# Transposes in place of identity products for half of the 64x64 turns in a triangular solve

## The chip, the cores and the metric

The kernel runs on one core of a Trainium2 chip. The metric is the device time of one execution in microseconds (us). A core has TensorE (PE; its weight loads are shown apart as PEld), VectorE (DVE), ScalarE (ACT), GpSimd (POOL) and SyncE (SP, which issues DMAs here). TensorE is an array of 128 by 128 cells. It reads its operands from on-chip memory with 128 partitions and writes to a second one, PSUM (`ps`), of eight banks. All data is 32-bit floating point.

## The reference

Three blocks run one after the other on 256 tokens with 1024 channels. The first mixes retention with a gated recurrence. The second has block attention, convolution, pooling and a feed-forward part. The third has two layers with feed-forward parts, cross attention, a spatial gate and, in layer 0, an RWKV mixer. The change is inside the RWKV mixer of layer 0. Cut to what matters:

```python
def rwkv7_time_mix(h, mu, w_rkv, ...):
    # r, k, v, decay, gate g, kk (k normalised per head) and b_h = kk * a_h from projections of h
    def step(state, inp):
        r_t, w_t, k_t, v_t, kk_t, b_t = inp
        sa = jnp.einsum('bhij,bhj->bhi', state, -kk_t)
        state = (state * w_t[:, :, None, :] + sa[..., None] * b_t[:, :, None, :]
                 + v_t[..., :, None] * k_t[:, :, None, :])
        y = jnp.einsum('bhij,bhj->bhi', state, r_t)
        return state, y
    _, ys = lax.scan(step, s0, xs)          # 256 steps, 16 heads, state 64 x 64 per head
    # normalised per head, scaled, plus a bonus term, gated
    return (y * g) @ w_o
```

The kernel computes it in chunks of 64 time steps. Inside a chunk the steps depend on each other through a triangular 64x64 matrix, and the kernel needs its inverse for each head and chunk: 16 heads times 4 chunks are 64 matrices.

## The kernel before, in words

The program is written by hand, engine by engine; the order on each engine is the order of the code, and engines wait for each other on named counters. For TensorE the mixer is the function `rw_tensor`. Its inner stretch is the inversion of the 64 matrices. They are named by (b, n, e, cc): `b` a block of two heads, `e` the head in it, `n` and `cc` the chunk (2n + cc). `problems(g)` lists the 16 matrices of group g, four groups in all, with `cc` as the innermost loop. Each matrix is a 64x64 tile, and `half(cc)` puts it on partitions 0 to 63 for cc = 0 and on 64 to 127 for cc = 1, for the operands and for the output alike. So with cc = 0 a product uses the quadrant of the array with rows 0 to 63 and columns 0 to 63, with cc = 1 the one with rows and columns 64 to 127.

The inversion is done in levels. First the current inverses (`V.inv`) are turned: each 64x64 tile is transposed into PSUM by a product with the identity (`turn`, L1857 to 1861), and ScalarE copies the result out (L2071), which gives `invt`. Next TensorE forms `low^T inv` (L1876), VectorE masks it (L2214), TensorE multiplies by the turned inverse (L1884), and VectorE subtracts that from the inverse (L2219). There are levels 1 to 5 of this. A turn stands ahead of each of the levels 1 to 5, so five in all, of 4 groups x 16 = 64 tiles. After the first turn comes one further stage of 64 products (L1868), and after level 5 comes L1896 with two products per matrix. Each group adds to a counter with its last instruction, whose cc is 1.

Other places that the rows name: L1811 forms matrices beforehand, with products whose row half goes by `e` and whose column half goes by `cc`, and L1905 comes after L1896 with rows by `cc` and columns by `e`, so that both use all four quadrants; L1805 is a product on the full array; L1779, L1828, L1834 and L1841 are transposes of 128x128 tiles on the full array; L1790 and L1791 are products with 64 rows each, the first on partitions 0 to 63, the second on 64 to 127. In the cross attention (`xattn_tensor`) L1460 are transposes of 128x128, L1449 and L1470 products of 256 columns.

Of the kernel before, what the change touches and what calls it, by code (L numbers as in the profile page):

```python
# [1650 lines left out]
def rw_views(c):  # L1651
    W = c.work
    tab = c.table[:, :, :].rearrange("p a b -> p (a b)")

    def blocks(flat):
        return flat.rearrange("p (b x) -> p b x", x=T)

    class V:
        bonus = c.pad[:, :, 0:T]
        lora1 = c.table[:, :, 0:288]  # L1660
        lora_wa = c.t1[:, :, :].rearrange("p a b -> p (a b)")
        lora_g = c.hid[:, :, :].rearrange("p a b -> p (a b)")
        lora_gt = c.th[:, :, :].rearrange("p a b -> p (a b)")[0:32, :]
        grow = [c.hid[:, i, :].rearrange("p (b x) -> p b x", x=T) for i in range(2)]
        vt, kt, bt, at = blocks(tab[:, 1024:3072]), c.xn, W[3], c.sq
        low, inv = W[2], W[6]
        invt_parts = (blocks(c.hid[:, :, :].rearrange("p a b -> p (a b)")), blocks(tab[:, 0:1024]))
        zed_parts = tuple(blocks(t[:, :, :].rearrange("p a b -> p (a b)")) for t in (c.th, c.t1))
        gk = gv = x1 = W[1]
        rk, rb, a1, mt, rt = W[0], W[4], c.sq, W[2], W[7]  # L1670
        state = [t.rearrange("p (b i) -> p b i", b=8) for t in (c.th[:, 0, :], c.th[:, 1, :], c.t1[:, 0, :])]
        pend = c.small[:, 160:192].rearrange("p (b n) -> p b n", b=8)
        neg_ka = c.small[:, 192:200]
    return V


def rw_invt(V, b):
    return V.invt_parts[b // 4][:, b % 4, :]


def rw_zed(V, b):
    return V.zed_parts[b // 4][:, b % 4, :]


def half(e):
    return slice(64 * e, 64 * e + 64)


def slot(n, e):

    return slice(128 * n + 64 * e, 128 * n + 64 * e + 64)


def in_bank(b, n, e):

    return slice(256 * (b % 2) + 128 * n + 64 * e, 256 * (b % 2) + 128 * n + 64 * e + 64)


def chunk(ch):
    return slice(64 * ch, 64 * ch + 64)  # L1700


def problems(g):

    return [(b, n, e, cc) for b in (2 * g, 2 * g + 1) for n in range(2) for e in range(2) for cc in range(2)]
# [31 lines left out]
def post_bank(g):  # L1737

    return (4, 6, 0, 2)[g]


def rw_tensor(c, pe):
    S, nc, W, V, mm = c.S, c.nc, c.work, rw_views(c), c.nc.tensor.matmul
    tr = nc.tensor.transpose
# [3 lines left out]
    for i, name in enumerate(("rw_r", "rw_k", "rw_v")):  # L1748
        n0, q0 = PLAN[name]
        for u in range(4):  # L1750
# [4 lines left out]
            if i == 2 and u == 1:  # L1755

                pe.wait_ge(S["rw_kk_sq"], 1)
                for b in range(KB):
                    ins = mm(c.ps[:, 4 + b // 2, (b % 2) * T:(b % 2) * T + T], c.c("sum_h"), c.xn[:, b, :],
                             start=True, stop=True)  # L1760
# [8 lines left out]
    for out, cols in ((c.ps[:, 5, 0:T], (128, 256)), (c.ps[0:32, 6, 0:T], (256, 288))):  # L1769
        for k in range(KB):  # L1770
            ins = mm(out, V.lora1[:, k, cols[0]:cols[1]], W[6][:, k, :], start=k == 0, stop=k == KB - 1)
# [4 lines left out]
    for g in range(4):  # L1776
        for b in (2 * g, 2 * g + 1):
            for n in range(2):
                ins = tr(c.ps[:, g, in_bank(b, n, 0).start:in_bank(b, n, 1).stop], W[2][:, b, n * P:n * P + P], ident)  # L1779
# [18 lines left out]
    for p in range(4):  # L1798
# [5 lines left out]
        for b in two:  # L1804
            ins = mm(c.ps[:, 0, (b % 2) * T:(b % 2) * T + T], c.c("sum_h"), W[6][:, b, :], start=True, stop=True)  # L1805
# [3 lines left out]
        for b, n, e, cc in every:  # L1809
            ch = 2 * n + cc  # L1810
            ins = mm(c.ps[half(cc), 1 + e, 128 * (b % 2) + 64 * n:128 * (b % 2) + 64 * n + 64],  # L1811
                     W[0][half(e), b, chunk(ch)], W[4][half(e), b, chunk(ch)], start=True, stop=True)
# [6 lines left out]
        for b, n, e, cc in every:  # L1819
            ch = 2 * n + cc  # L1820
            out = c.ps[half(cc), 3 + e, 256 * (b % 2) + 128 * n:256 * (b % 2) + 128 * n + 128]
            ins = mm(out.rearrange("p (a t) -> p a t", a=2), W[4][half(e), b, chunk(ch)],
                     c.big[half(e), 0:8:7, b, chunk(ch)], start=True, stop=True)
        ins.then_inc(S["rw_pair"], 1)

        for b in two:
            for n in range(2):
                ins = tr(c.ps[:, 5, in_bank(b, n, 0).start:in_bank(b, n, 1).stop], W[4][:, b, n * P:n * P + P], ident)  # L1828
# [3 lines left out]
        for b in two:  # L1832
            for n in range(2):
                ins = tr(c.ps[:, 0, in_bank(b, n, 0).start:in_bank(b, n, 1).stop], W[0][:, b, n * P:n * P + P], ident)  # L1834
# [4 lines left out]
        for b in two:  # L1839
            for n in range(2):  # L1840
                ins = tr(c.ps[:, 5, in_bank(b, n, 0).start:in_bank(b, n, 1).stop], W[1][:, b, n * P:n * P + P], ident)  # L1841
# [4 lines left out]
        for b, n, e, cc in every:  # L1846
            ch = 2 * n + cc
            out = c.ps[half(cc), 6 + e, 256 * (b % 2) + 128 * n:256 * (b % 2) + 128 * n + 128]
            ins = mm(out.rearrange("p (a t) -> p a t", a=2), W[1][half(e), b, chunk(ch)],
                     c.big[half(e), 0:8:7, b, chunk(ch)], start=True, stop=True)  # L1850
# [5 lines left out]
    def turn(g):  # L1856
        for b, n, e, cc in problems(g):  # L1857
            out, x, one = (c.ps[half(cc), 4 + g, in_bank(b, n, e)], V.inv[half(cc), b, slot(n, e)],
                           ident[half(cc), half(cc)])
            ins = mm(out, x, one, start=True, stop=True)  # L1860
        ins.then_inc(S["rw_solve_mm"], 1)

    for g in range(4):
        pe.wait_ge(S["rw_inv"], mask_step("q", 0, g))
        turn(g)
    for g in range(4):
        for b, n, e, cc in problems(g):
            ins = mm(c.ps[half(cc), g, in_bank(b, n, e)], V.gk[half(cc), b, slot(n, e)], V.vt[half(cc), b, slot(n, e)],  # L1868
                     start=True, stop=True)
        ins.then_inc(S["rw_post_mm"], 1)  # L1870
    for l in range(1, 6):
        for g in range(4):
            pe.wait_ge(S["rw_inv"], mask_step("q", l - 1, g))
            pe.wait_ge(S["rw_copied"], (20 if l == 1 else 24 + 4 * (l - 1)) + g + 1)
            for b, n, e, cc in problems(g):
                ins = mm(c.ps[half(cc), 4 + g, in_bank(b, n, e)], V.low[half(cc), b, slot(n, e)],  # L1876
                         V.inv[half(cc), b, slot(n, e)], start=True, stop=True)
            ins.then_inc(S["rw_solve_mm"], 1)
        for g in range(4):
            pe.wait_ge(S["rw_inv"], mask_step("z", l, g))  # L1880
            if l == 1:
                pe.wait_ge(S["rw_copied"], 24 + g + 1)
            for b, n, e, cc in problems(g):
                ins = mm(c.ps[half(cc), g, in_bank(b, n, e)], rw_invt(V, b)[half(cc), slot(n, e)],  # L1884
                         rw_zed(V, b)[half(cc), slot(n, e)], start=True, stop=True)
            ins.then_inc(S["rw_solve_mm"], 1)
        if l < 5:
            for g in range(4):
                pe.wait_ge(S["rw_inv"], mask_step("q", l, g))
                turn(g)  # L1890

    for g in range(4):
        pe.wait_ge(S["rw_inv"], mask_step("q", 5, g))
        for b, n, e, cc in problems(g):
            for i, x in enumerate((V.gv, V.at)):
                ins = mm(c.ps[half(cc), post_bank(g) + i, in_bank(b, n, e)], V.inv[half(cc), b, slot(n, e)],  # L1896
                         x[half(cc), b, slot(n, e)], start=True, stop=True)
        ins.then_inc(S["rw_post_mm"], 1)
    for g in range(4):
        pe.wait_ge(S["rw_copied"], 44 + g + 1)  # L1900
        pe.wait_ge(S["rw_post"], 0 + g + 1)
        for b, n, e, cc in problems(g):
            ch = 2 * n + cc
            out = c.ps[half(e), post_bank(g) + cc, 256 * (b % 2) + 128 * n:256 * (b % 2) + 128 * n + 128]
            ins = mm(out.rearrange("p (a t) -> p a t", a=2), V.a1[half(cc), b, slot(n, e)],  # L1905
                     c.big[half(cc), 3:5, b, slot(n, e)], start=True, stop=True)
# [70 lines left out]
    for g in range(4):  # L1977
        pe.wait_ge(S["rw_copied"], 52 + 3 + g // 2)
        for b in (2 * g, 2 * g + 1):
            ins = mm(c.ps[:, g, (b % 2) * T:(b % 2) * T + T], c.c("mean_h"), W[7][:, b, :], start=True, stop=True)  # L1980
        ins.then_inc(S["rw_mean"], 1)
    for g in range(4):
        pe.wait_ge(S["rw_cen_sq"], g + 1)
        for b in (2 * g, 2 * g + 1):
            ins = mm(c.ps[:, 4 + g, (b % 2) * T:(b % 2) * T + T], c.c("mean_h"), W[6][:, b, :],
                     start=True, stop=True)
# [521 lines left out]
```

## Time and profile before

| | |
|---|---|
| median of 3 runs | 2217.01 us (2215.61 to 2217.4) |
| the profiled execution | 2217.01 us |
| its span, first to last instruction | 2215.2 us |
| mean granted TensorE clock | 0.988 |
| PE busy | 2133.6 us (96%), 16158 records |
| DVE busy | 949.5 us (43%) |
| ACT busy | 330.6 us (15%) |
| POOL busy | 673.8 us (30%) |

Matmuls are pipelined: the duration of a record runs from its start to its end, so records overlap and the time that a run of them costs is read from start to start. Sizes such as `64*64` are the rows and columns of the array that are used, `64x64` is the operand. A product of 32-bit data leaves two matmul records, and a group of instructions shows both.

### The profile page before, as it was taken

To read this page: it belongs to the slowest core of one execution; us is meant where nothing else is said; L and a number is where in the kernel's file an instruction comes from. 1 tells how busy PE (TensorE), PEld (TensorE's weight loads), DVE (VectorE), ACT (ScalarE), POOL (GpSimd) and SP (SyncE) were. 2 spreads that over 40 slices of the span, in tenths; PEclk is the share of its full clock that TensorE was granted. 3 is DMA by queue.
4 is the path that set the end of the run, shared out by engine and by line. 5 is a ranking of instruction groups with operands and counts; after the bars stand their busy time and mean duration, and the time that the engine had idled before them with its cause. 6 is when DMAs were issued, how large, how long until landed. Compare 5 with 4: busy or idle time off the path is not lost.

```text
span 2215.2 us, 37172 instructions
## 1 busy us (share of the span) xinstructions
PE 2133.6 (96%) x16158; PEld 1949.2 (88%) x16158; DVE 949.5 (43%) x1627; ACT 330.6 (15%) x671; POOL 673.8 (30%) x513
## 2 busy tenths in 40 slices
PE   7999998999999999999798999999999999999998
PEld 6887886888888999987597889999999988889998
DVE  1534224132224676244665337743773203126752
ACT  1142012111111100003422110001000111021000
POOL 0000000000002588500000028885888000025884
PEclk9999999999999999999899999999999999999999
DMA  7333354244443444532000324444444543424442
GB/s 289 133 114 114 133 153 160 101 149 152 151 151 133 153 169 166 188 138 106 1 4 22 133 97 171 172 172 153 172 168 165 183 152 116 150 99 157 165 170 77
DMA packets 43429, 307.48 MB, mean 139 GB/s; under 512 B 5112, under 2 KB 5368, under 8 KB 7056
## 3 DMA queue, kind: packets, MB, share of 16 engines
q1 hardware_dynamic: 40320, 291.78, 36.8%
q0 software_dynamic: 2384, 9.41, 1.5%
q10 hardware_dynamic: 576, 4.06, 0.4%
q8 instruction: 123, 2.02, 0.4%
q14 instruction: 26, 0.21, 0.0%
HBM read 302.61 MB, written 2.62 MB: 138 GB/s over the span
## 4 chain that ended last, share of the span: by engine, by line
PE 90%; DVE 4%; DMA 3%; issue 2%; ACT 1%; POOL 0%; SPq 0%; DVEq 0%; ACTq 0%; POOLq 0%
PE ps L510 35%; PE ps L256 23%; PE ps L292 14%; PE ps L253 4%; PE ps L270 3%; DMA bias_rows<-sb_relg 2%; PE ps L326 1%; PE ps L1860 1%; PE ps L1876 1%; PE ps L1884 1%; DMA sb_ring<-stream 1%; PE ps L1470 1%; DVE sb_xn L2136 1%; DMA sb_table<-bias_rows 0%; PE ps L1449 0%
## 5 line engine op out<-in xcount | busy, mean ns | idle before, releaser
L482 POOL TENSOR_TENSOR sb_table<-sb_ring 128x512 f32<-128x512 f32 x83 | 105.9, 1276 | 1052.2 <-DMA sb_ring<-stream 573.2
L510 PE MATMUL ps<-sb_work,sb_ring 128*128 128x128 f32 x2688 | 322.4, 275 | 0.0
L510 PEld LDWEIGHTS ps<-sb_work,sb_ring 128*128 128x128 f32 x2688 | 311.1, 192 | 0.0
L292 PE MATMUL ps<-sb_work,sb_ring 128*128 128x256 f32 x1024 | 225.1, 383 | 9.7 <-issue 6.8
L292 PEld LDWEIGHTS ps<-sb_work,sb_ring 128*128 128x128 f32 x1024 | 196.0, 192 | 39.0 <-issue 9.9
L510 PE MATMUL ps<-sb_work,sb_table 128*128 128x128 f32 x1560 | 198.1, 275 | 0.0
L256 PE MATMUL ps<-sb_h,sb_ring 128*128 128x256 f32 x896 | 197.5, 381 | 0.0
L256 PE MATMUL ps<-sb_xn,sb_ring 128*128 128x256 f32 x896 | 196.2, 379 | 0.0
L256 PEld LDWEIGHTS ps<-sb_h,sb_ring 128*128 128x128 f32 x896 | 170.7, 191 | 25.5 <-issue 2.3
L256 PEld LDWEIGHTS ps<-sb_xn,sb_ring 128*128 128x128 f32 x896 | 169.9, 190 | 25.9 <-issue 3.3
L510 PEld LDWEIGHTS ps<-sb_work,sb_table 128*128 128x128 f32 x1560 | 185.9, 192 | 0.0
L485 POOL TENSOR_TENSOR sb_ring<-sb_ring 128x512 f32<-128x512 f32 x124 | 175.7, 1417 | 0.0
L510 PE MATMUL ps<-sb_xn,sb_ring 128*128 128x128 f32 x1280 | 156.0, 275 | 0.0
L256 PE MATMUL ps<-sb_work,sb_ring 128*128 128x256 f32 x704 | 154.6, 379 | 0.0
L510 PEld LDWEIGHTS ps<-sb_xn,sb_ring 128*128 128x128 f32 x1280 | 149.7, 192 | 0.2
L256 PEld LDWEIGHTS ps<-sb_work,sb_ring 128*128 128x128 f32 x704 | 133.8, 190 | 18.2
L484 POOL TENSOR_TENSOR sb_table<-sb_table,sb_ring 128x512 f32<-128x512 f32 x83 | 116.7, 1406 | 6.5
L270 PE MATMUL ps<-sb_work,sb_ring 128*128 128x256 f32 x384 | 91.8, 397 | 22.0 <-DMA sb_ring<-stream 16.5
L487 POOL TENSOR_TENSOR sb_table<-sb_ring,sb_table 128x512 f32<-128x512 f32 x83 | 112.0, 1349 | 0.0
L1386 DVE SCALAR_TENSOR_TENSOR sb_work<-ps,sb_par,sb_work 128x255 f32<-128x255 f32 (+1 forms) x88 | 38.4, 478 | 169.7 <-ACT sb_work L1265 167.1
L270 PEld LDWEIGHTS ps<-sb_work,sb_ring 128*128 128x128 f32 x384 | 75.8, 200 | 35.7 <-issue 21.0
L510 PE MATMUL ps<-sb_work,sb_pad 128*128 128x128 f32 x776 | 98.1, 275 | 0.0
(373 smaller groups left out, 2689.8 us busy)
## 6 DMA issues: line engine op xcount, KB each, us to landing
sb_ring<-stream SPq DMA_DIRECT2D x276, 1024.0 KB, 4.8
sb_table<-decay ACTq DMA_DIRECT2D x1, 1536.0 KB, 14.9
bias_rows<-sb_relg POOLq DMA_DIRECT2D x1, 1536.0 KB, 34.7
sb_con<-consts ACTq DMA_DIRECT2D x1, 1280.0 KB, 9.3
sb_table<-lora POOLq DMA_DIRECT2D x1, 1152.0 KB, 6.3
sb_h<-x SPq DMA_DIRECT2D x1, 1024.0 KB, 5.5
sb_work<-gates ACTq DMA_DIRECT2D x1, 1024.0 KB, 19.4
sb_work<-mem POOLq DMA_DIRECT2D x1, 1024.0 KB, 6.5
```

What stands on the lines that cost most here:

```text
L253: mm = c.nc.tensor.matmul(out[:, m, :], x[:, k, m * P:m * P + P], w[:, k, :], start=k == 0, stop=k == KB - 1)
L256: mm = c.nc.tensor.matmul(out[:, m, :], w[:, k, m * P:m * P + P], x[:, k, :], start=k == 0, stop=k == KB - 1)
L270: mm = c.nc.tensor.matmul(c.bank(q)[:, m * T:m * T + T], w[:, k, m * P:m * P + P], x[:, k, :], start=k == 0 and m == 0, stop=k == KB - 1, ...
L292: mm = c.nc.tensor.matmul(c.ps[:, 4 + m // 2, (m % 2) * T:(m % 2) * T + T], w[:, k, m * P:m * P + P], x2(k), start=first and k == 0 and m ...
L326: mm = c.nc.tensor.matmul(c.ps[:, 4, 0:T], c.c("mean_c"), c.sq[:, b, :], start=b == 0, stop=b == KB - 1)
L482: v.tensor_tensor(s[:, 0], a[1][0], a[1][1], ALU.add).then_inc(S["fw_ready"], 1)
L484: v.tensor_tensor(s[:, 1], s[:, 0], a[0][0], ALU.subtract).then_inc(S["fw_ready"], 1)
L485: v.tensor_tensor(a[1][0], a[0][0], a[1][0], ALU.subtract).then_inc(S["fw_ready"], 1)
L487: v.tensor_tensor(s[:, 2], a[0][1], s[:, 1], ALU.subtract).then_inc(S["fw_ready"], 1)
L510: ins = mm(fast_bank(c, g, b)[:, i * P:i * P + P], left[p](k % 4), right[p](k), start=first and i == 0 and j == 0, stop=last and j == len( ...
L1386: ins = v.scalar_tensor_tensor(out=cv, in0=c.bank(q)[:, m * T:m * T + T - tap], scalar=w, in1=cv, op0=ALU.mult, op1=ALU.add)
L1470: ins = mm(c.ps[:, 7 - 3 * (hd % 2), d * T:d * T + T], v[:, k, (2 * hd + d) * P:(2 * hd + d) * P + P], W[4][:, 2 * (hd % 2) + k, :], start ...
```

## The change

Where `turn` transposes a tile with cc = 0 by a product with the identity, it now does so with the transpose instruction, which takes the same operands and output; tiles with cc = 1 stay products. The instruction is of the same opcode on the same 64x64 quadrant with a flag for transposing. The order of instructions is the same on each engine, and no wait or counter changes.

```diff
@@ rw_tensor, turn(g)
         for b, n, e, cc in problems(g):
             out, x, one = (c.ps[half(cc), 4 + g, in_bank(b, n, e)], V.inv[half(cc), b, slot(n, e)],
                            ident[half(cc), half(cc)])
-            ins = mm(out, x, one, start=True, stop=True)
+            ins = mm(out, x, one, start=True, stop=True) if cc else tr(out, x, one)
         ins.then_inc(S["rw_solve_mm"], 1)
```

## Rows read from the trace of the kernel before

**Rows 1.** The page: engines; the chain that ended last by engine; span and clock.

```profile
PE 2133.6 (96%) x16158; PEld 1949.2 (88%) x16158; DVE 949.5 (43%) x1627; ACT 330.6 (15%) x671; POOL 673.8 (30%) x513
PE 90%; DVE 4%; DMA 3%; issue 2%; ACT 1%; POOL 0%; SPq 0%; DVEq 0%; ACTq 0%; POOLq 0%
core 0: 2215.2 us, clock 0.988
```

**Rows 2.** TensorE in order of time: start us, us, line, shapes, xrecords.

```profile
1117.08 3.93 PE L1860 MATMUL ps<-sb_con,sb_work 64*64 64x64 f32 x128
1120.81 3.93 PE L1876 MATMUL ps<-sb_work 64*64 64x64 f32 x128
1124.54 2.06 PE L1884 MATMUL ps<-sb_th,sb_hid 64*64 64x64 f32 x64
...
1128.28 3.93 PE L1860 MATMUL ps<-sb_con,sb_work 64*64 64x64 f32 x128
...
1161.88 7.57 PE L1896 MATMUL ps<-sb_work 64*64 64x64 f32 x253
```

**Rows 3.** Groups by line, 1102 to 1162 us: xrecords, busy us, mean ns, idle before.

```profile
L1860 PE MATMUL ps<-sb_con,sb_work 64*64 64x64 f32 x640 | 19.7, 218 | 1.5 <-issue 1.5
L1876 PE MATMUL ps<-sb_work 64*64 64x64 f32 x640 | 19.6, 218 | 0.0
L2219 DVE TENSOR_TENSOR sb_work<-sb_work,ps 128x512 f32<-128x512 f32 x19 | 13.0, 686 | 4.7 <-PE ps L1884 4.7
L2214 DVE TENSOR_TENSOR sb_th<-ps,sb_con 128x512 f32<-128x512 f32 x10 | 6.9, 691 | 19.1 <-PE ps L1876 19.1
L2214 DVE TENSOR_TENSOR sb_t<-ps,sb_con 128x512 f32<-128x512 f32 x10 | 6.9, 691 | 2.4 <-PE ps L1876 2.4
L2071 ACT ACTIVATE sb_hid<-ps 128x512 f32<-128x512 f32 x10 | 6.0, 597 | 36.5 <-PE ps L1860 36.5
L2071 ACT ACTIVATE sb_table<-ps 128x512 f32<-128x512 f32 x10 | 6.0, 597 | 3.4 <-PE ps L1860 3.4
```

**Rows 4.** TensorE in order of time, four quadrants and the full array.

```profile
1091.43 1.13 PE L1805 MATMUL ps<-sb_work,sb_con 128*128 128x256 f32 x4
1092.49 0.69 PE L1811 MATMUL ps<-sb_work 64*64 64x64 f32 x32
```

**Rows 5.** TensorE in order of time: halves side by side, and L1896's end.

```profile
1045.05 0.48 PE L1790 MATMUL ps<-sb_work,sb_t 64*128 64x256 f32 x1 [0.37 <-DVE sb_work L2141]
1045.06 0.48 PE L1791 MATMUL ps<-sb_work,sb_t 64*128 64x256 f32 x1
1045.37 0.38 PE L1790 MATMUL ps<-sb_work,sb_t 64*128 64x256 f32 x1
1045.38 0.38 PE L1791 MATMUL ps<-sb_work,sb_t 64*128 64x256 f32 x1
...
1169.34 3.66 PE L1905 MATMUL ps<-sb_work 64*64 64x128 f32 x125
1172.77 0.22 PE L1915 MATMUL ps<-sb_work,sb_table 64*64 64x64 f32 x2
```

**Rows 6.** TensorE in order of time: transposes (L1779, L1460) on the full array.

```profile
1042.72 1.97 PE L1779 MATMUL ps<-sb_con,sb_work 128*128 128x128 f32 x16
...
1271.54 1.89 PE L1449 MATMUL ps<-sb_work 128*128 128x256 f32 x8
1273.26 0.60 PE L1460 MATMUL ps<-sb_con,sb_work 128*128 128x128 f32 x4
1273.70 1.89 PE L1470 MATMUL ps<-sb_work 128*128 128x256 f32 x8
1275.46 0.66 PE L1460 MATMUL ps<-sb_con,sb_work 128*128 128x128 f32 x4
```

**Rows 7.** All engines in order of time: first turn, its copies, the masks.

```profile
1102.12 3.95 PE L1860 MATMUL ps<-sb_con,sb_work 64*64 64x64 f32 x128 [1.47 <-issue]
1103.31 0.60 ACT L2071 ACTIVATE sb_hid<-ps 128x512 f32<-128x512 f32 x1 [3.58 <-PE ps L1860]
...
1110.78 0.69 DVE L2214 TENSOR_TENSOR sb_th<-ps,sb_con 128x512 f32<-128x512 f32 x1 [8.76 <-PE ps L1876]
...
1117.31 0.69 DVE L2219 TENSOR_TENSOR sb_work<-sb_work,ps 128x512 f32<-128x512 f32 x1 [0.25 <-PE ps L1884]
```

**Rows 8.** Stretches: A:B us, busy (xrecords) by engine, granted clock (PEclk), DMA.

```profile
1102.10:1105.85 3.75, 3.73 (x127) 3.75 (x129) 0.00 (x0) 1.79 (x3) 0.00 (x0) 1.00 0.02 4
1117.05:1161.85 44.80, 44.80 (x1543) 44.80 (x1540) 28.39 (x49) 9.55 (x16) 0.00 (x0) 1.00 0.02 5
1042.00:1102.00 60.00, 45.66 (x532) 31.17 (x530) 43.88 (x80) 32.38 (x66) 0.00 (x0) 0.86 0.00 1
...
1271.00:1278.00 7.00, 6.96 (x38) 5.88 (x39) 4.34 (x13) 4.05 (x13) 0.00 (x0) 1.00 0.00 1
```

## The prediction, made before the change was run

> **What bounds the kernel now.** I read the page's engine shares and its chain first. TensorE has work in 96% of the span, and 90% of the chain that ended last is its own [rows 1]. Then I read TensorE's instructions in order of time through the stretch that holds the changed line, L1860. From 1102.12 us [rows 7] to 1161.88 us [rows 2] it works without a gap: 16 stages of 64 small products each, every one 3.73 us after the one before. Five of them are `turn` stages (L1860). The grouping by line over this stretch says the same from the other side [rows 3]: the matmuls have no idle time but the 1.5 us ahead of the first turn, while ScalarE idles 36.5 + 3.4 us for the turns, and VectorE 19.1 + 2.4 us and 4.9 us for the products of L1876 and L1884. Whatever TensorE gains or loses in a turn therefore reaches the end of the kernel, and no other engine covers it.
>
> Next, what makes a turn 3.73 us long. Each of its 64 products leaves two records (320 products in five turns, x640 in [rows 3]), so 128 records in 3.73 us, 29.2 ns from start to start. But the 29.2 ns is not the price of a record. The products lie in two quadrants of the array: with cc = 0 the operands and the output are on partitions 0 to 63, with cc = 1 on 64 to 127. I call them the low and the high quadrant. Three rows tell how quadrants share the time.
>
> - L1811 spreads 16 products over all four quadrants. Its 32 records take 0.69 us with the 0.22 us of the last one in it (mean 218 ns in [rows 3]), so 0.47 us for 31 steps, 15 ns each [rows 4]. Were a record 29.2 ns on any quadrant, they would need 0.90 us. Per quadrant it is 8 records in 0.47 us, 59 ns each. In a turn it is 64 records per quadrant in 3.73 us, 58.3 ns each. So a 64-column record holds its own quadrant for 58.3 ns, and quadrants run side by side.
> - L1905, with 128 columns in four quadrants, takes 1172.77 - 1169.34 = 3.43 us for 125 records, 27.4 ns each, so 110 ns per record in its quadrant [rows 5]. The full array takes 1273.70 - 1273.26 = 0.44 us for four 128-column transposes, 110 ns each [rows 6]. A quadrant streams as fast as the whole array, and half of 110 ns, for 64 columns, is 55 ns, near the 58.3 ns.
> - L1896 places two products in the low quadrant, then two in the high one. If records started strictly in the program's order, a group of four products would take 6 x 58.3 ns = 0.35 us (of 8 records in a row, the two lots overlap only where they meet), and 32 groups 11.2 us. They take 1169.34 - 1161.88 = 7.46 us [rows 2, 5], 64 products in each quadrant at 2 x 58.3 ns. L1790 and L1791 show it record by record: both start within 10 ns, then both again 0.32 us later, though the program has L1790's two records first [rows 5]. Each quadrant works off its own records.
>
> So a turn takes as long as its fuller quadrant: 32 products x 2 records x 58.3 ns = 3.73 us.
>
> **The change.** Of the 64 products of a turn the 32 of the low quadrant become transposes; the 32 of the high one stay products. No instruction is added, dropped or moved on any engine, and no wait changes.
>
> - Records. A transpose of 32-bit data leaves one record where a product leaves two: 16 transposes of L1779 are x16 [rows 6], 320 products of L1860 are x640 [rows 3]. Removed are 5 x 32 = 160 records (and 160 weight loads), all in the low quadrant.
> - Low quadrant: from 64 to 32 records a turn, 3.73 to 1.87 us if a 64-column transpose takes 58.3 ns. This is hidden entirely, by the high quadrant.
> - High quadrant: 64 records a turn as before, 3.73 us. The last instruction of each group of 16, which releases ScalarE, has cc = 1 and is in this quadrant. So the release, the stage's length and the next stage's start stay.
> - Alternation. The engine now goes from transpose to product and back 32 times a turn. On the full array that is free: the four transposes at 1273.26 are followed 0.44 us later by the products of L1470, and the eight products at 1273.70 take 1.89 us, as the eight of L1449 do, where four transposes also stand ahead [rows 6]. I take nothing for it.
> - A lone quadrant. No row shows one quadrant with a product while the other is idle or transposes. If the high quadrant's record fell to 55 ns (above), 5 x 64 x 3.3 ns = 1.1 us would be gained. If the two did not overlap at all, 160 x 58.3 ns = 9.3 us would be lost. I take 0, the value of rows 4 and 5, where the step per quadrant is 58 to 59 ns with two quadrants at work as with four.
>
> Sum against the profiled execution: 2215.2 us span [rows 1] + 0 = 2215.2 us. That execution took 2217.01 us as a whole, 1.8 us around the span, and this is also the median of the three runs. Forecast: 2217.0 us.
>
> **Rivals.** A measurement of this kernel can tell about 0.2%, 4.4 us, from no change.
>
> 1. A record is what costs, 29.2 ns wherever it lies. Then 160 fewer give 160 x 29.2 = 4.67 us: 2212.3 us, just past the bound for faster. For it speaks only the even step within a turn. Against it speak L1811's 15 ns and L1896's pairs. The gain would be kept if it came: with turns of 2.80 us, the copies of L2071 (0.60 us each, the first 1.19 us after the turn starts) and the masks of L2214 and L2219 (0.69 us, the last at 1117.31, 0.23 us into the next turn, whose fourth group would need it 2.1 us in) all end before they are needed [rows 7].
>
> 2. The other side: a transpose in one quadrant and a product in the other do not run together. The row that bears on it is an absence: every transpose of the trace is on the full 128*128 array, where nothing is beside it [rows 6]. Its price by rows: the high quadrant's 117 ns per pair plus 58.3 ns for the transpose, instead of 117 ns. 160 x 58.3 ns = 9.3 us, so 2226.3 us, slower. It decides from 28 ns lost per pair on (4.4 us / 160). If the array also drained at each turn-over, I price that by the changes between quadrants and full array: L1470's eight records of 256 columns take 1.76 us from start to the next start, 0.22 us each [rows 6], so L1805's four should take 0.88 us; they stand 1.06 us ahead of L1811 [rows 4], 0.2 us for a change in and a change out. With 160 x 0.26 us = 41 us the time is 2258 us. Against rival 2: on the full array the two kinds alternate freely [rows 6], and quadrants have been independent in all else [rows 4, 5]. The Trainium skill, "TensorEngine Tiling (Array Packing)", section "Feature Incompatibilities", says that splitting the array by columns and the transpose mode for 32-bit inputs exclude each other on this chip. By that rule, read as the two taking turns, the sum would be this rival's; no transpose of this trace lies on a part of the array, so no run here shows it yet.
>
> 3. The granted clock falls in the turns. It is 1.00 in each stretch of the solve, and 0.86 over the 60 us ahead, where TensorE has 45.7 us of work in 60 and stands idle in between [rows 8]. After the change the high quadrant stays busy through each turn, so I see no idle time that would bring it down. If it fell to 1.2 GHz for the turns alone, they would take up to twice as long, 5 x 3.73 = 18.7 us more: 2235.7 us. The Trainium skill, "TensorE: Matmul & The Clock Gate", "Part 4: PE-mode transpose", holds that transposes do not count as activity for the clock. By it the half of the turns that is transposed would count as idle. The trace has only short runs of transposes: four at a time between products in the stretch from 1271 us, and the clock stays at 1.00 there, the 2.4 GHz level [rows 8].
>
> **How the numbers follow.** No change, by the fuller quadrant: 63%. Rival 1: 12%, all faster. Rival 2 without drains 13%, with drains 6%; rival 3: 4%; another stall of the same kind 2%: slower, 25% together. The time is that of the likeliest, 2217.0 us, whose own range is 2215 to 2219 us (1.1 us down for the lone quadrant, some scatter up, since the three runs span 2215.6 to 2217.4). The range for 8 in 10 takes in rival 1 at 2212.3 and the cheap form of rival 2 at 2226.3: 2212 to 2228 us. The drains, most of the clock and part of the rest stay out, about 12%.
>
> **What would show it.** In the new trace L1860 should have x480 matmul records, and a turn should still be 3.73 us from its first start to that of L1876 or L1868. If it is 2.80 us, the count of records rules, and step "a quadrant holds its record for 58.3 ns" is wrong. If it is 5.6 us or more, the two kinds don't overlap; with 12 us, there are drains. ScalarE's copies of L2071 should stay 0.93 us apart. A granted clock below 1.00 between 1102 and 1162 us would be rival 3. If the stages are as forecast and the whole still moves by more than 4.4 us, the argument that nothing else is touched is wrong.

## The result: 83 us slower

| | before | the change |
|---|---|---|
| median | 2216.31 us (4 runs) | 2299.32 us (4 runs) |
| ratio | | 1.0373, 95% interval 1.0356 to 1.0392 |
| profiled execution, span | 2215.2 us | 2297.2 us |
| mean granted clock | 0.988 | 0.969 |

The forecast was 2217.0 us, with a range to 2228 us. The time lies far outside it, on the side of rivals 2 and 3, which together had 23%.

The page of the change. The engines' line answers to the first of [rows 1]:

```profile
PE 2215.5 (96%) x15998; PEld 1999.8 (87%) x15998; DVE 949.4 (41%) x1627; ACT 330.9 (14%) x671; POOL 673.8 (29%) x513
```

TensorE has 160 records fewer, 16158 to 15998, as forecast, and 82 us more busy time. No other engine's work moved.

TensorE in order of time after the change (start us, us, line, shapes, records), which answers to [rows 2]:

```profile
1103.16 18.59 PE L1860 MATMUL ps<-sb_con,sb_work 64*64 64x64 f32 x95 [1.46 <-issue]
1121.39 0.36 PE L1868 MATMUL ps<-sb_table,sb_work 64*64 64x64 f32 x1
...
1134.05 18.71 PE L1860 MATMUL ps<-sb_con,sb_work 64*64 64x64 f32 x95
1152.41 0.36 PE L1876 MATMUL ps<-sb_work 64*64 64x64 f32 x1
...
1158.81 0.22 PE L1884 MATMUL ps<-sb_th,sb_hid 64*64 64x64 f32 x1
...
1162.74 17.68 PE L1860 MATMUL ps<-sb_con,sb_work 64*64 64x64 f32 x95
```

A turn takes 18.2 us (1103.16 to 1121.39) and 18.4 us (1134.05 to 1152.41) instead of 3.73. The five take 88.8 us against 18.7, so +70.2 us. The stage behind each turn is longer too, though nothing in it changed: 6.40 us (1152.41 to 1158.81) for a stage of 3.73, +11.1 us over the five. Together that is 81 of the 82 us. The rest stands ahead of the turns: the products of L1884 before a turn take 3.93 us (1158.81 to 1162.74) instead of 3.73, four times, +0.8 us, which I put down to the step from a product to the first transpose. The stretches tell why (A:B us, length, PE busy (xrecords), granted clock, DMA share, GB/s), to be held against [rows 8]:

```profile
1103.16:1107.00 3.84, 3.84 (x28) 1.00 0.02 4
1107.00:1121.39 14.39, 14.39 (x69) 0.50 0.00 0
...
1137.70:1152.41 14.71, 14.71 (x72) 0.50 0.00 1
1152.41:1158.80 6.39, 6.39 (x129) 0.55 0.02 4
```

Two things act. At full clock a record already takes 3.84 / 28 = 137 ns, not 29. Then, 3.8 us into the first turn, the clock falls to 1.2 GHz, and it is still there for most of the stage behind the second. PE busy shows nothing of either: it is 100% in every row.

### The profile page after: what moved, and what is told of

It reads as the page before. It is cut to its first block, busy times and chain, and to the rows that moved or that the text cites. A ratio compares the mean times of both kernels' runs of the same rounds, so it can differ in the third digit from the quotient of the medians.

```text
span 2297.2 us, 36852 instructions
## 1 busy us (share of the span) xinstructions
PE 2215.5 (96%) x15998; PEld 1999.8 (87%) x15998; DVE 949.4 (41%) x1627; ACT 330.9 (14%) x671; POOL 673.8 (29%) x513
## 4 chain that ended last, share of the span: by engine, by line
PE 90%; DVE 4%; DMA 3%; issue 2%; ACT 1%; POOL 0%; SPq 0%; DVEq 0%; ACTq 0%; POOLq 0%
PE ps L510 34%; PE ps L256 22%; PE ps L292 13%; PE ps L253 4%; PE ps L1860 4%; PE ps L270 3%; DMA bias_rows<-sb_relg 2%; PE ps L1876 1%; PE ps L326 1%; PE ps L1884 1%; DMA sb_ring<-stream 1%; PE ps L1470 1%; DVE sb_xn L2136 1%; DMA sb_table<-bias_rows 0%; PE ps L1449 0%
## 5 line engine op out<-in xcount | busy, mean ns | idle before, releaser
L256 PEld LDWEIGHTS ps<-sb_work,sb_ring 128*128 128x128 f32 x704 | 133.8, 190 | 18.2
```

The costliest lines, as they stand in the source:

```text
L256: mm = c.nc.tensor.matmul(out[:, m, :], w[:, k, m * P:m * P + P], x[:, k, :], start=k == 0, stop=k == KB - 1)
```

## The experiments

The question was what costs: the transpose in a quadrant by itself (theory T below), its standing beside a product in another, or each change between the two kinds (theory S); and whether the clock fell by that or because of the transposes as such (theory C). Each group of timed kernels ran beside the kernel before, whose medians there were 2217.35 to 2217.52 us.

### One change of kind per eight instructions: `grouped`, and its control `prod_grouped`

```diff
-        for b, n, e, cc in problems(g):
+        for b, n, e, cc in sorted(problems(g), key=lambda p: p[3]):
```

`grouped` has this edit on the change, `prod_grouped` on the kernel before.

> The change with its order altered: in each group of a turn the 8 transposes of the low quadrant come first, then the 8 products of the high one. So there are 8 changes of kind in a turn instead of 64, with the same 32 transposes. The after trace gives the prices at full clock: transpose to product 171 ns, the product's second record 107 ns on, then 149 ns to the next transpose; 428 ns a pair against 117 ns. Theory S (each change of kind empties the split array): a group is 7 x 58 + 171 + 15 x 58 + about 50 + 149 ns = about 1.65 us, a turn 6.6 us against 3.73, five turns +14 us: about 2231 us, clock 1.00 in the turns. Theory T (a transpose in a quadrant is itself slow, whatever stands beside it): 160 x 311 ns = +50 us and the clock loss on top, as in the change: 2266 to 2299 us. Theory C (transposes don't keep the clock up, and the clock is the first cause): the clock falls in the turns as in the change, +20 us or more.

> No transposes: the 64 products of before, but in each group the 8 of the low quadrant first, then the 8 of the high one. Control for the order of the run grouped. If each quadrant works off its own records over 16 records or more, a turn stays 3.73 us and the time 2217 us. If the quadrants overlap only over few records, up to 7.5 us a turn and +19 us: 2236 us; then the same part of grouped's time is the order's, not the changes of kind's.

Measured: `grouped` 2229.83 us, ratio 1.0055 (1.0038 to 1.0071); `prod_grouped` 2227.31 us, one run. The granted clock is 1.00 in both through 1101 to 1180 us. A turn of `grouped`, with the same 32 transposes as the change:

```profile
1101.78 6.41 PE L1860 MATMUL ps<-sb_con,sb_work 64*64 64x64 f32 x93 [1.46 <-issue]
1107.97 0.27 PE L1868 MATMUL ps<-sb_table,sb_work 64*64 64x64 f32 x1
```

It is 6.2 us, not 18.2. Theory T (a transpose is slow in itself) and theory C (transposes let the clock fall) are out: all 160 transposes are there, for +12.4 us, near the 2231 us of theory S. But the order alone costs nearly as much. `prod_grouped` shows a turn of 6.0 us with products alone:

```profile
1101.57 6.22 PE L1860 MATMUL ps<-sb_con,sb_work 64*64 64x64 f32 x125 [1.46 <-issue]
1107.58 0.27 PE L1868 MATMUL ps<-sb_table,sb_work 64*64 64x64 f32 x1
```

So products alone pay +9.9 us for the order: quadrants overlap only over a few records in the queue, not over the 16 that stand in a row here. The 2.5 us between the two runs aren't the whole price of the 40 changes of kind in `grouped`: in an order this nearly serial, a transpose also saves time by its missing record. As an estimate, with the prices measured below, a group without any overlap is 8 x 56 + 8 x 117 + 255 ns = 1.64 us and a turn 6.6 us; 6.2 us were measured. My "each quadrant works off its own records" holds only for near neighbours, as in [rows 5].

### Half the transposes: `half_dose`

Shown against the change:

```diff
-            ins = mm(out, x, one, start=True, stop=True) if cc else tr(out, x, one)
+            ins = mm(out, x, one, start=True, stop=True) if cc or e else tr(out, x, one)
```

> Only the tiles with cc = 0 and e = 0 are transposes, 16 in a turn instead of 32; the order is that of the change, so a transpose stands among three products. Theory S and T alike: half of the 160 pairs pay 311 ns, +25 us: 2241 us at full clock. If the clock falls as in the change (measured there: +82 us, of which 50 us are the pairs at full clock), up to +41 us: 2257 us. The run tells whether the clock's part is proportional or has a threshold: granted clock in the turns 1.00, or below.

Measured: 2261.95 us, ratio 1.0206 (1.0189 to 1.0223), over the upper end expected. 80 transposes at 0.31 us are 25 us, and the other 20 us go to the clock. The 0.31 us holds here too: before the clock falls in the first turn, a transpose starts 0.54 us after the one before it, and the four products in its place took 0.23 us. With 160 transposes the clock's part is 31 us (below), so it isn't in proportion. All but the start of the first turn is at 1.2 GHz:

```profile
1102.70:1103.80 1.10, 1.09 (x15) 1.00 0.00 0
1102.70:1115.50 12.80, 12.79 (x112) 0.54 0.01 1
```

### The parts by themselves: `probes`, `probes2`, `probes3`

Each is the kernel before with runs of instructions ahead of the first turn, whose results nothing uses. The core of the three (`rows` and `cols` stand in `probes2` and `probes3` alone):

```diff
+    lo, hi = half(0), half(1)
+    def tile(r, s, k, bank=4):
+        return c.ps[s, bank, 64 * (k % 8):64 * (k % 8) + 64], V.inv[r, k % 8, 0:64], ident[r, r]
+    full = c.ps[:, 5, 0:P], V.inv[:, 0, 0:P], ident
+    rows = c.ps[:, 6, 0:64], V.inv[lo, 0, 0:P], ident[lo, lo]
+    cols = c.ps[lo, 7, 0:P], V.inv[:, 0, 0:64], ident
...
+    for k in range(16):
+        tr(*tile(lo, lo, k))                            # L1889 of probes
+        mm(*tile(lo, lo, k), start=True, stop=True)     # L1890
...
+    for k in range(16):
+        tr(*tile(lo, lo, k))                            # L1895 of probes
+        mm(*tile(hi, hi, k), start=True, stop=True)     # L1896
```

> Before the first turn stand ten runs of TensorE instructions on data that is ready, results unused; each has its own lines. Expected at full clock, per instruction or pair. (1) full array, transpose and product alternating: S with the split array as condition: 109 + 2 x 109 = 328 ns a pair, no extra; S without that condition: about 328 + 200 ns or more. (2) product low and product high quadrant alternating: 117 ns a pair. (3) products in the high quadrant alone: 117 ns each if a lone quadrant keeps its pace, more if the 107 ns between a product's records in the after trace is a lone quadrant's pace (about 165 to 215 ns). (4) transposes in the low quadrant alone: S: 58 ns each; T: 170 ns or more. (5) transposes in the quadrant of rows 0 to 63 and in that of rows 64 to 127, both with columns 0 to 63, alternating: S: 58 ns a pair, overlapping; T or exclusion: 117 ns or more. (6) transpose and product alternating in the same low quadrant: S: as between two quadrants, 370 to 430 ns a pair; if the cost lies between quadrants alone: 58 + 117 = 175 ns. (7) transpose low, product high alternating, as in the change: 428 ns a pair at full clock, about 646 ns at 1.2 GHz.

> Runs of TensorE instructions before the first turn, results unused, with 24 full-array products (5.3 us) between them. (a) 160 transposes in a row on the full array and (b) 160 in the low quadrant: theory S: 109 and 56 ns each, granted clock 1.00 throughout, since nothing empties the array; theory C (transposes as such let the clock fall): 1.2 GHz well within the 17 us of (a) and at the end of the 9 us of (b). (c) products on the low quadrant and on the full array alternating, no transpose at all: each change of geometry costs about 0.1 us, so about 109 + 219 + 200 = 0.5 us a pair; if the clock falls here too, it follows the emptied array, not the transposes; if not, it takes transposes. (d) transpose and product alternating with 64 rows and all columns, (e) with all rows and 64 columns: the full array takes 332 ns a pair and a quadrant 428 at half as many columns. If the column split is the condition, (d) costs 56 or 109 + 2 x 58 ns, about 175 ns a pair, and (e) 450 ns or more; if any split is, both are 400 ns or more.

> Again runs of TensorE instructions before the first turn with full-array products between them. (f) one product in the low quadrant, two in the high one, in turn: if the fuller quadrant sets the time, 2 x 117 = 233 ns a triple; if records counted wherever they lie, 6 x 29 = 175 ns; if the queue reaches too short, up to 350 ns. (g) transposes alone with 64 rows and all columns, (h) products of that shape: they give the base of the 287 ns pair of probes2: if (g) + (h) is about 287 ns, a row split has no price for a change of kind. (i) transposes alone with all rows and 64 columns, (k) products of that shape, (l) both alternating at 1.00: probes2 had 593 ns a pair; (i) + (k) about 330 ns would leave about 260 ns for two changes, as in a quadrant (428 - 56 - 117 = 255 ns): then the column split is the condition. (m) products only, low quadrant and 64-row form alternating for 40 pairs: each change of geometry empties the array, with few cells at work and no transpose. Theory S on the clock: it falls to 1.2 GHz within the run, as it did in the change; theory C: it stays at 1.00.

The change's own pair, transpose low and product high, in `probes` at granted clock 1.00:

```profile
1142.19 0.33 PE L1896 MATMUL ps<-sb_con,sb_work 64*64 64x64 f32 x2
1142.44 0.24 PE L1895 MATMUL ps<-sb_con,sb_work 64*64 64x64 f32 x1
1142.61 0.33 PE L1896 MATMUL ps<-sb_con,sb_work 64*64 64x64 f32 x2
1142.87 0.24 PE L1895 MATMUL ps<-sb_con,sb_work 64*64 64x64 f32 x1
```

Transpose to transpose is 0.43 us (428 ns in each step at this clock, and 640 ns after the clock fell at 1145 us). The transpose starts 0.25 us after the product's first record, and the next product 0.17 us after the transpose. Nothing overlaps. With both in the same low quadrant it is the same 0.43 us, so it isn't a matter between quadrants:

```profile
1129.53 0.24 PE L1889 MATMUL ps<-sb_con,sb_work 64*64 64x64 f32 x1
1129.70 0.33 PE L1890 MATMUL ps<-sb_con,sb_work 64*64 64x64 f32 x2
1129.96 0.24 PE L1889 MATMUL ps<-sb_con,sb_work 64*64 64x64 f32 x1
```

On the full array, in the same kernel, the alternation has a pair each 0.33 us, which is 109 + 2 x 112 ns with no extra:

```profile
1111.73 0.27 PE L1873 MATMUL ps<-sb_con,sb_work 128*128 128x128 f32 x1
1111.84 0.39 PE L1874 MATMUL ps<-sb_con,sb_work 128*128 128x128 f32 x2
1112.07 0.27 PE L1873 MATMUL ps<-sb_con,sb_work 128*128 128x128 f32 x1
```

That separates it: same kinds, same flag, and only the division of the array differs. `probes2` alternates in a row half (64 rows, all columns), and `probes3` in a column half (all rows, 64 columns), both at 1.00:

```profile
1169.13 0.22 PE L1888 MATMUL ps<-sb_con,sb_work 64*128 64x64 f32 x1
1169.19 0.38 PE L1889 MATMUL ps<-sb_con,sb_work 64*128 64x64 f32 x2
1169.41 0.22 PE L1888 MATMUL ps<-sb_con,sb_work 64*128 64x64 f32 x1
```

```profile
1152.21 0.30 PE L1897 MATMUL ps<-sb_con,sb_work 128*64 128x128 f32 x1
1152.44 0.43 PE L1898 MATMUL ps<-sb_con,sb_work 128*64 128x128 f32 x2
1152.81 0.30 PE L1897 MATMUL ps<-sb_con,sb_work 128*64 128x128 f32 x1
```

Each kind alone in the low or high quadrant (`probes`: products, then transposes) and in the column half (`probes3`: transposes, then products), all at 1.00:

```profile
1120.00 2.96 PE L1879 MATMUL ps<-sb_con,sb_work 64*64 64x64 f32 x48
1122.89 1.86 PE L1881 MATMUL ps<-sb_con,sb_work 64*64 64x64 f32 x30
...
1134.47 2.78 PE L1889 MATMUL ps<-sb_con,sb_work 128*64 128x128 f32 x24
...
1142.55 3.71 PE L1893 MATMUL ps<-sb_con,sb_work 128*64 128x128 f32 x32
```

Pairs against the same two kinds run alone, the middle step (median) from start to start at full clock, in ns:

| shape | transpose alone | product alone | alternating | two changes cost |
|---|---|---|---|---|
| full array, 128 columns streamed | 109 | 223 | 332 | 0 |
| row half, 64 streamed | 62 | 223 | 287 | 2 |
| column half, 128 streamed | 109 | 218 | 593 | 266 |
| quadrant, 64 streamed | 56 | 117 | 428 | 255 |

So the condition is a division by columns (all transposes here were in columns 0 to 63). There each change between transpose and product costs about 130 ns in both sizes measured, and with it goes the overlap between quadrants. The Trainium skill, "TensorEngine Tiling (Array Packing)", "Feature Incompatibilities", has column tiling and the transpose mode for 32-bit inputs exclude each other. The runs agree in time: a transpose does run in a quadrant, 56 ns each in a row, but not side by side with a product, and this rule of the Trainium skill pointed to the very condition.

Two more results of the probes. Transposes in two row halves with columns 0 to 63 do overlap with each other, 28 ns a record against 56 alone (L1883 and L1884 of `probes`), so these quadrants stay independent while the kind is one. And one low product to two high ones, alternating, take 233 ns a triple (L1875 to L1877 of `probes3`): the fuller quadrant sets the time, as the prediction's first part had it.

**The clock.** 160 transposes in a row on the full array and 160 in the low quadrant leave it at 1.00 (`probes2`):

```profile
1109.70:1127.10 17.40, 17.40 (x161) 1.00 0.00 1
1132.60:1141.60 9.00, 9.00 (x162) 1.00 0.01 4
```

Products alone, with the shape alternating between a quadrant and a row half, take 617 ns a pair where the two alone take 117 + 223 ns. They let the clock fall after 5.6 us and keep it down (`probes3`):

```profile
1169.60:1175.20 5.60, 5.60 (x38) 1.00 0.01 3
1175.40:1206.40 31.00, 31.00 (x124) 0.50 0.00 1
```

There is no transpose in that stretch. So the transposes as such are neither enough for the fall nor needed: theory C fails here as in `grouped`. The Trainium skill, "TensorE: Matmul & The Clock Gate", "Part 4: PE-mode transpose", holds that transposes don't count as activity; at 17.40 us of nothing but transposes with the clock at 1.00, these runs differ, and they decide.

What does let it fall stays open. It isn't every stall: a quadrant product and a full-array product in turn, 674 ns a pair, stayed at 1.00 for 16 us (`probes2`, L1883 and L1884). Three more stretches of `probes2`, pairs in the row half, what followed them, and pairs in the column half:

```profile
1168.80:1173.50 4.70, 4.70 (x49) 1.00 0.02 3
1174.00:1177.20 3.20, 3.20 (x18) 0.50 0.00 0
1180.60:1190.00 9.40, 9.40 (x50) 1.00 0.00 0
```

The row half's pairs pay nothing for the change of kind, and the clock fell right behind them; the column half's pairs pay 266 ns each and kept it. For the change itself the runs show less, but enough: the same 32 transposes a turn kept the clock at 1.00 with 8 changes of kind (`grouped`) and lost it with 64, and in `probes` both runs of 428 ns pairs in quadrants lost it by themselves (0.50 from 1134.8 and from 1145.1 us).

### The turn on the full array: `full_turn`, and `four_products`

If the full array changes kind for nothing, the turn belongs there. Its core:

```diff
-        for b, n, e, cc in problems(g):
-            out, x, one = ...
-            ins = mm(out, x, one, start=True, stop=True)
+        for b in (2 * g, 2 * g + 1):
+            for n in range(2):
+                ins = tr(c.ps[:, 4 + g, in_bank(b, n, 0).start:in_bank(b, n, 1).stop],
+                         V.inv[:, b, n * P:n * P + P], ident)
...
-                ins = mm(c.ps[half(cc), 4 + g, in_bank(b, n, e)], V.low[half(cc), b, slot(n, e)],
+                ins = mm(c.ps[half(e), 4 + 2 * (g // 2) + cc, in_pair(g, b, n)], V.low[half(cc), b, slot(n, e)],
...
-                ins = mm(c.ps[half(cc), g, in_bank(b, n, e)], rw_invt(V, b)[half(cc), slot(n, e)],
-                         rw_zed(V, b)[half(cc), slot(n, e)], start=True, stop=True)
+                ins = mm(c.ps[half(cc), 2 * (g // 2) + e, in_pair(g, b, n)], rw_invt(V, b)[half(e), slot(n, cc)],
+                         rw_zed(V, b)[half(e), slot(n, cc)], start=True, stop=True)
```

> A turn done with 16 transposes of 128x128 tiles on the full array in place of 64 small products. One such transpose takes the four tiles of two heads and two chunks at once and leaves them with head and chunk exchanged between partitions and columns; so L1876 now takes rows by cc and columns by e, L1884 rows by e and columns by cc, which uses all four quadrants, in banks shared by pairs of groups (VectorE waits for the pair). Theory S (a change of kind is dear only where the array is split, full-array transposes are free): a turn 16 x 109 = 1.75 us, the stages L1876 and L1884 64 x 2 x 58.3 / 4 = 1.87 us each, with two changes of geometry 5.7 us a level against 11.2; then VectorE's 8 masks of 0.69 us and 1.7 us of other work, 7.2 us a level, set the pace: 5 x 3.5 to 4 us gained, about 2199 us, clock as VectorE's waits allow. Rival: full-array transposes beside quadrant products pay the drain too, 0.2 us a level and more, or the clock falls because TensorE idles a third of the time: 2205 to 2217 us.

> full_turn with its turns done by 64 small products again, no transposes, but in all four quadrants (rows by cc, columns by e). If full_turn's 10 us come from the use of four quadrants with VectorE setting the pace, the time is the same within 0.2%: 2205 to 2211 us, a turn about 1.9 us. If they come from the full-array transposes, the time goes back to 2213 to 2217 us.

Measured: `full_turn` 2207.40 us, ratio 0.9958 (0.9942 to 0.9975), the only version that beats the kernel before, by 10.1 us and not by the 18 expected. `four_products` 2217.33 us, ratio 1.0001 (0.9992 to 1.0011): it doesn't match `full_turn`, so four quadrants with VectorE setting the pace don't explain the gain, and it falls back as the other branch of the expectation had it. The waits of each in the solve (engine, line, for whom, us in total, times, longest); `full_turn` first:

```profile
ACT sb_hid L2082 <- PE ps L1871: 30.2, 6, 7.8
DVE sb_th L2226 <- PE ps L1887: 8.8, 5, 6.9
DVE sb_work L2231 <- PE ps L1895: 5.5, 5, 1.3
```

```profile
ACT sb_hid L2083 <- PE ps L1872: 38.9, 5, 9.4
DVE sb_th L2227 <- PE ps L1888: 20.9, 5, 8.2
DVE sb_work L2232 <- PE ps L1896: 7.6, 6, 1.6
```

VectorE waits 8.8 us for the first product stage in one and 20.9 us in the other. The first turn is short in both (1.9 us), but in `four_products` it fills banks that two groups share, so that ScalarE's copies, and the products behind them, start by pairs. That the pairing is the whole of the difference is argued from these rows and from the code; I ran no version with the sharing alone. A small part is the clock: it is 1.00 through the solve of `full_turn`, and in `four_products` it is down for 3.2 us (1125.2 to 1128.4 us), worth at most 1.6 us of the 10. By this reading the full-array transpose has its worth in that it needs one bank a group.

## Why the prediction was wrong

**What held.** TensorE sets the end here and nothing covers it: 82 us more on it are 82 us more in the span. 160 records went, as forecast (L1860 from x640 to x480). That the fuller quadrant sets the time was right for products and for neighbours (the 233 ns triple).

**The step that failed: "Alternation. ... I take nothing for it."** It carried a row of the full array [rows 6] over to quadrants. The row was right for what it showed (332 ns a pair, no extra) and says nothing on an array divided by columns, where two changes cost 255 ns. It also voided "this is hidden entirely, by the high quadrant": the 56 ns of the transpose, meant to lie beside the product, come on top. Per pair 428 ns against 117, so 160 x 311 ns = 49.8 us at full clock.

**Rival 2** had the mechanism, and in its form with drains nearly the size: 160 x 0.26 us = 41 us against 49.8 us measured at full clock. It had 6%, since I put the Trainium skill's rule about the very combination behind the general independence of quadrants. That the array empties at each change can't be seen in a trace; what the runs show is the price and the missing overlap. The low chance was the misjudgement. All that spoke against it came from rows in which no change of kind took place on a divided array.

**Rival 3** was priced at 18.7 us as a thing by itself, with 4%. In fact it came with rival 2: with 8 changes of kind a turn instead of 64 the clock stayed at 1.00 (`grouped`). Turns at full clock would be 5 x 32 x 428 ns = 68.5 us; they took 88.8, 20.3 us more, and 11.1 us more lie in the stages behind them: 31 us in all. "The high quadrant stays busy through each turn" was wrong because of the failed step: it works 117 ns in 428. 49.8 + 31.4 = 81.2 us, of 82.0 measured in the span. The other 0.8 us are the four steps into a turn, 0.2 us each. Why a quadrant's pairs bring the clock down and a column half's don't stays open.

**The range** took the rivals one at a time. Rival 2's drained form brought rival 3 along, and the two together would have been 41 + 19 = 60 us, still 22 short. The clock's loss within the turns was near its price, 20.3 us against 18.7, by luck: it was priced for turns of 3.73 us that double, and came in turns of 13.7 us, of which only a part ran at the low clock and which grew there by about half (428 to 640 ns a pair). What was missing is 9 us in the size of the drains and 11 us in the stages behind.

## What to carry to other kernels

A cost of nothing read on the full array isn't evidence for an array divided into quadrants: look for a row of the same shape, and if there is none, a warning of the Trainium skill on that combination deserves more than a few per cent. Do transposes on the full array, or in long runs of one kind; if they must stand in a column half, count 130 ns for every change and no overlap. And when an added stall thins the work of TensorE, price a fall of the clock with it, over the longer stage and over what follows; not every stall here brought it.

## What the runs showed of the hardware that I had not expected

- A change between transpose and product is free on the full array and on a row half (0 and 2 ns a pair) and costs 255 to 266 ns a pair when the array is divided by columns.
- Quadrants overlap over few records only: 8 products low, then 8 high, make a turn of 6.0 us, alternating one by one 3.73 us.
- The clock stays at 1.00 through 17.4 us of transposes alone, and falls 5.6 us into a run of products that alternate between a quadrant and a row half, with no transpose among them.
